# Splitting the last stage's weights on GpSimd in the two stages before it, and loading them as ready pairs

**Trace summary.** One profiled execution on the slowest core, in us unless ns is written; L12 is line 12 of the kernel. 1 busy time (PEld: TensorE's weight loads), 2 busy tenths in 40 slices (PEclk: granted clock), 3 DMA queues, 4 the chain that ended last, 5 costly groups with the idle time before them and its releaser, 6 DMA issues. The chain is left out here.

```text
span 2984.4 us, 38667 instructions
## 1 busy us (share of the span) xinstructions
PE 2717.8 (91%) x13838; PEld 2252.3 (75%) x13838; DVE 1491.6 (50%) x2302; ACT 1040.3 (35%) x1812; POOL 176.6 (6%) x169
## 2 busy tenths in 40 slices
PE   6999999967773879999999999999999989999997
PEld 4787878855553768888778888777888767898985
DVE  6454443338774665665566444456444325422224
ACT  3323232314443343434424444424444321232220
POOL 1000000010000100000011000011000000000000
PEclk9999999988875999999999999999999989999998
DMA  6555454420216455766657666656665545555542
GB/s 202 167 181 166 164 173 129 141 95 29 79 52 224 153 182 175 235 206 196 213 165 239 219 207 205 206 185 210 207 223 187 175 153 159 171 170 162 163 154 97
DMA packets 357083, 508.80 MB, mean 170 GB/s; under 512 B 26624, under 2 KB 208944, under 8 KB 356896
## 3 DMA queue, kind: packets, MB, share of 16 engines
q1 hardware_dynamic: 319728, 466.59, 48.6%
q10 hardware_dynamic: 34496, 31.08, 3.0%
q0 software_dynamic: 2672, 8.66, 0.9%
HBM read 411.92 MB, written 94.31 MB: 170 GB/s over the span
## 5 line engine op out<-in xcount | busy, mean ns | idle before, releaser
L1728 DVE SCALAR_TENSOR_TENSOR p_res<-p_res,p_ps_d 128x512 f32<-128x512 f32 (+1 forms) x340 | 232.3, 686 | 469.6 <-PE p_ps_d L113 463.1
L111 PE MATMUL p_ps_u<-p_xh,p_wh 128*128 128x512 f32 (+1 forms) x1280 | 452.9, 354 | 5.3 <-DVE p_xl L1779 5.3
L112 PE MATMUL p_ps_u<-p_xh,p_wl 128*128 128x512 f32 (+1 forms) x1280 | 451.6, 353 | 0.0
L113 PE MATMUL p_ps_u<-p_xl,p_wh 128*128 128x512 f32 (+1 forms) x1280 | 451.4, 353 | 0.0
L111 PE MATMUL p_ps_d<-p_wh,p_hh 128*128 128x512 f32 (+1 forms) x1088 | 433.2, 398 | 16.5 <-DVE p_res L1728 14.5
L112 PE MATMUL p_ps_d<-p_wh,p_hl 128*128 128x512 f32 (+1 forms) x1088 | 429.5, 395 | 0.0
L113 PE MATMUL p_ps_d<-p_wl,p_hh 128*128 128x512 f32 (+1 forms) x1088 | 428.1, 394 | 0.0
L1642 ACT ACTIVATE p_wh<-p_wst 128x1024 fp32r<-128x1024 f32 x288 | 293.8, 1049 | 269.2 <-PE p_ps_d L113 225.4
L1786 DVE TENSOR_TENSOR p_r<-p_r 128x512 f32<-128x512 f32 (+1 forms) x160 | 95.7, 598 | 462.1 <-ACT p_hh L1672 462.1
L1665 ACT ACTIVATE p_r<-p_ps_u 128x512 f32<-128x512 f32 (+1 forms) x160 | 83.6, 523 | 575.9 <-PE p_ps_u L113 575.9
L111 PEld LDWEIGHTS p_ps_u<-p_xh,p_wh 128*128 128x128 f32 x1280 | 241.4, 189 | 35.4 <-DVE p_xl L1779 6.2
(11 more groups left out here) (156 smaller groups left out, 4266.5 us busy)
## 6 DMA issues: line engine op xcount, KB each, us to landing
p_wl<-wlo_scratch SPq DMA_DIRECT2D x216, 512.0 KB, 5.1
p_wst<-in_w_up SPq DMA_DIRECT2D x128, 512.0 KB, 6.1
p_wst<-in_w_down SPq DMA_DIRECT2D x128, 512.0 KB, 4.7
wlo_scratch<-p_wl SPq DMA_DIRECT2D x72, 512.0 KB, 3.2
p_wst<-in_w_in SPq DMA_DIRECT2D x128, 256.0 KB, 3.4
p_kk<-ks_scratch SPq DMA_DIRECT2D x84, 256.0 KB, 5.9
p_vv<-vs_scratch SPq DMA_DIRECT2D x84, 256.0 KB, 4.7
p_wst<-in_w_out SPq DMA_DIRECT2D x32, 512.0 KB, 5.7
```

What stands on the lines that cost most here:

```text
L111: pe.matmul(out, lhs_hi, rhs_hi, start=first, stop=False, skip_group_check=skip)
L112: pe.matmul(out, lhs_lo, rhs_hi, start=False, stop=False, skip_group_check=skip)
L113: return pe.matmul(out, lhs_hi, rhs_lo, start=False, stop=last, skip_group_check=skip)
L1728: dve.scalar_tensor_tensor(out=acc, in0=acc, scalar=scale, in1=ps_d[:c, d % DB, :], op0=ALU.mult, op1=ALU.add).then_inc(d_free, 1)
```

**Old kernel.**

| what | value |
|---|---|
| median time | 2987.49 us |
| span of the profiled execution | 2984.4 us |
| TensorE busy | 2717.8 us (91%) |
| VectorE busy | 1491.6 us (50%) |
| ScalarE busy | 1040.3 us (35%) |
| GpSimd busy | 176.6 us (6%) |
| DMA | 508.80 MB, mean 170 GB/s |
| the main queue's packets | 48.6% of 16 engines' span |
| last stage, VectorE's remainders (L1755) | 86.1 us in 72 |
| last stage, weight loads | 288 raw units and 216 remainders of 512 KB |

**Task.**

```python
def trunk(x, c_k, c_v, s_gla, s_conv):
    x = layer_norm(x, ln_in_g, ln_in_b)
    mix = token_mixer(x, w_in, ..., w_out, ...)
    x = layer_norm(DEEPNORM_ALPHA * x + mix, ln1_g, ln1_b)
    ff = jnp.square(jax.nn.relu(x @ w_up)) @ w_down          # w_up (1024, 4096), w_down (4096, 1024)
    x = layer_norm(DEEPNORM_ALPHA * x + ff, ln2_g, ln2_b)

def token_mixer(x, w_in, ..., w_out, ...):
    gq, gk, gv, gr, glow, sq, sk, sv, cb, cc, ch = split_cols(x @ w_in)
    go = ...    # gated linear attention, 4 heads, by chunks of 64 tokens, with a state carried along
    so = ...    # stick-breaking attention, 4 heads of 64, strictly causal
    co = ...    # short gated convolution, 256 channels
    return concatenate([go, so, co]) @ w_out, ...            # w_out (1024, 1024)
```

**Modification.** GpSimd now makes both halves of each of the 72 units once: the 8 units of `w_out` and 32 of `w_up` in the first stage, spread over its units of work after the first chunk, the 32 of `w_down` in the second stage, two with each of the first 16 tiles. A unit is loaded (512 KB), copied to the rounded half, subtracted, and the pair of halves is stored to DRAM (1 MB). The first stage has one buffer for this, the second three. The last stage loads a ready pair (1 MB, one DMA) for each of its 288 units into a ring of five; its staging buffers, ScalarE's copies, VectorE's subtractions and the stores of remainders are gone.

```diff
+def weight_units():
+
+    found = {}
+    for x in range(2):
+        for h in range(2):
+            for q in range(2):
+                found[("out", x, h, q)] = len(found)
+    for c in range(D_FF // P // 4):
+        for f in range(4):
+            found[("up", c, f)] = len(found)
+        for h in range(2):
+            for q in range(2):
+                found[("down", c, h, q)] = len(found)
+    return found
+
+
+def load_weight_unit(sp, a, dst, key):
+
+    kind, *w = key
+    if kind == "up":
+        c0 = (w[0] * 4 + w[1]) * P
+        return sp.dma_start(dst.rearrange("p (k f) -> p k f", k=KT), a["w_up"][0].rearrange("(k p) f -> p k f", p=P)[:, :, c0:c0 + P])
+    x, h, q = w
+    src, r0 = a["w_out" if kind == "out" else "w_down"][0], 4 * x + 2 * q
+    return sp.dma_start(dst.rearrange("p (f n) -> p f n", f=2), src.rearrange("(f p) n -> p f n", p=P)[:, r0:r0 + 2, 512 * h:512 * h + 512])
+
...
+        praw, ppair = s.sb("praw", [P, 1024]), s.sb("ppair", [P, 2, 1024], F32R)
...
+
+        halved = [key for key in weight_units() if key[0] != "down"]
+        began = [x for x, st in enumerate(order) if st[0] == "unit"][len(by_chunk[0])]
+        spread, at_, n_half = order[:began], 0.0, 0
+        total = sum(units[st[1]]["n"] if "m0" in units[st[1]] else 512 for st in order[began:] if st[0] == "unit")
+        for st in order[began:]:
+            spread.append(st)
+            if st[0] == "unit":
+                at_ += (units[st[1]]["n"] if "m0" in units[st[1]] else 512) / total
+                if n_half < len(halved) and at_ * (len(halved) + 1) >= n_half:
+                    spread.append(("halve", n_half))
+                    n_half += 1
+        order = spread
+        assert n_half == len(halved)
...
+                elif what == "halve":
+                    n = at[0]
+                    if n:
+                        sp.wait_ge(p_lo, n)
+                        sp.dma_start(wpair_dram[weight_units()[halved[n - 1]]], ppair[:].bitcast(F32)).then_inc(p_out, 16)
+                    load_weight_unit(sp, a, praw[:], halved[n]).then_inc(p_in, 16)
+            sp.wait_ge(p_lo, len(halved))
+            sp.dma_start(wpair_dram[weight_units()[halved[-1]]], ppair[:].bitcast(F32)).then_inc(p_out, 16)
+            sp.wait_ge(p_out, 16 * len(halved))
 
...
+                elif what == "halve":
+                    n = at[0]
+                    pool.wait_ge(p_in, 16 * (n + 1))
+                    if n:
+                        pool.wait_ge(p_out, 16 * n)
+                    pool.tensor_copy(ppair[:, 0, :], praw[:]).then_inc(p_hi, 1)
+                    pool.wait_ge(p_hi, n + 1)
+                    pool.tensor_tensor(ppair[:, 1, :], praw[:], ppair[:, 0, :].bitcast(F32), ALU.subtract).then_inc(p_lo, 1)
...
+        WB = 3
+        praw, ppair = s.sb("praw", [P, WB, 1024]), s.sb("ppair", [P, WB, 2, 1024], F32R)
...
+                if j < len(halved) // 2:
+                    order += [("halve", 2 * j), ("halve", 2 * j + 1)]
...
+
+        def store_halves(sp, n):
+            sp.wait_ge(p_lo, n + 1)
...
+                    n = it[1]
+                    if n >= 2:
+                        store_halves(sp, n - 2)
+                    if n >= WB:
+                        sp.wait_ge(p_lo, n - WB + 1)
+                    load_weight_unit(sp, a, praw[:, n % WB, :], halved[n]).then_inc(p_in[n % WB], 16)
                 elif it[0] == "norm":
                     store_tile(sp, it[1])
+            for n in range(len(halved) - 2, len(halved)):
+                store_halves(sp, n)
+            for q in range(WB):
+                sp.wait_ge(p_out[q], 16 * len([n for n in range(len(halved)) if n % WB == q]))
...
+            for n in range(len(halved)):
+                pool.wait_ge(p_in[n % WB], 16 * (n // WB + 1))
+                if n >= WB:
+                    pool.wait_ge(p_out[n % WB], 16 * (n // WB))
+                pool.tensor_copy(ppair[:, n % WB, 0, :], praw[:, n % WB, :]).then_inc(p_hi, 1)
+                pool.wait_ge(p_hi, n + 1)
+                pool.tensor_tensor(ppair[:, n % WB, 1, :], praw[:, n % WB, :], ppair[:, n % WB, 0, :].bitcast(F32), ALU.subtract).then_inc(p_lo, 1)
...
-    WRING, WSTG, DB = 4, 2, 3
+    WRING, DB = 5, 3
...
-        wst = s.sb("wst", [P, WSTG, 1024])
-        wh = s.sb("wh", [P, WRING, 1024], F32R)
-        wl = s.sb("wl", [P, WRING, 1024], F32R)
+        wp = s.sb("wp", [P, WRING, 2, 1024], F32R)
...
         def wait_halves(eng, u):
 
-            if home[u] == u:
-                eng.wait_ge(wlo_done, made[u + 1])
-            else:
-                eng.wait_ge(whi_done, u + 1)
-                eng.wait_ge(wl_in[u % WRING], came[u])
+            eng.wait_ge(w_arrived[u % WRING], 16 * (u // WRING + 1))
...
             for what, *at in order:
-                if what == "w_load":
+                if what == "w":
...
-                elif what == "w" and home[at[0]] == at[0]:
-                    u = at[0]
-                    sp.wait_ge(wlo_done, made[u + 1])
-                    sp.dma_start(wlo_dram[u], wl[:, u % WRING, :].bitcast(F32)).then_inc(wl_stored[u % WRING], 16)
-                elif what == "w":
-                    u = at[0]
-                    for x in range(WRING):
-                        sp.wait_ge(wl_stored[x], 16 * len([v for v in range(u) if home[v] == v and v % WRING == x]))
-                    kind, no = unit_count[u - WRING]
-                    sp.wait_ge(d_mm if kind == "d" else up_mm, no)
-                    sp.dma_start(wl[:, u % WRING, :].bitcast(F32), wlo_dram[home[u]]).then_inc(wl_in[u % WRING], 16)
+                    if u >= WRING:
+                        kind, no = unit_count[u - WRING]
+                        sp.wait_ge(d_mm if kind == "d" else up_mm, no)
...
             for what, *at in order:
-                if what == "w":
-                    u = at[0]
-                    act.wait_ge(w_loaded[u % WSTG], 16 * (u // WSTG + 1))
-                    if u >= WRING:
-                        kind, no = unit_count[u - WRING]
-                        act.wait_ge(d_mm if kind == "d" else up_mm, no)
-                    act.activation(wh[:, u % WRING, :], wst[:, u % WSTG, :], ACT.Copy).then_inc(whi_done, 1)
-                elif what == "mix":
...
-                if what == "w" and home[at[0]] == at[0]:
-                    u = at[0]
-                    if u >= WRING:
-                        dve.wait_ge(wl_stored[u % WRING], 16 * len([v for v in range(u) if home[v] == v and v % WRING == u % WRING]))
-                    dve.wait_ge(whi_done, u + 1)
-                    dve.tensor_tensor(wl[:, u % WRING, :], wst[:, u % WSTG, :], wh[:, u % WRING, :].bitcast(F32), ALU.subtract).then_inc(wlo_done, 1)
```

More of the change, by code:

```diff
@@ L113, in split_product, with phase_in @@
     return pe.matmul(out, lhs_hi, rhs_lo, start=False, stop=last, skip_group_check=skip)
-def phase_in(nc, a, x_tile, xn_dram, zt_dram, gv_dram, mixt_dram, ks_dram, vs_dram, k_p, v_p, k_s, v_s, lasting):
+def phase_in(nc, a, x_tile, xn_dram, zt_dram, gv_dram, mixt_dram, ks_dram, vs_dram, wpair_dram, k_p, v_p, k_s, v_s, lasting):
     WW = 528
@@ L160, in phase_in @@
         out_st, cs_out = lasting.results, lasting.conv_states
+        p_in, p_hi, p_lo, p_out = S("p_in"), S("p_hi"), S("p_lo"), S("p_out")
         gtiles, n = [], 0
@@ L586, in _, with phase_gla @@
                     mm.then_inc(unit_done, 1)
-def phase_gla(nc, a, zt_dram, gv_dram, mixt_dram, lasting):
+def phase_gla(nc, a, zt_dram, gv_dram, mixt_dram, wpair_dram, lasting):
     GG = [(g * 512, 512) for g in range(SEQ // 512)] + [(SEQ, DEC)]
@@ L642, in phase_gla @@
         on_st = s.sems("on_st", 2)
+        p_in, p_hi, p_lo, p_out = s.sems("p_in", WB), S("p_hi"), S("p_lo"), s.sems("p_out", WB)
+        halved = [key for key in weight_units() if key[0] == "down"]
         def level_blocks(g):
@@ L758, in phase_gla @@
         block = s.stack.enter_context(nc.Block())
+        def store_halves(sp, n):
+            sp.wait_ge(p_lo, n + 1)
+            sp.dma_start(wpair_dram[weight_units()[halved[n]]], ppair[:, n % WB, :, :].bitcast(F32)).then_inc(p_out[n % WB], 16)
         def store_tile(sp, j):
@@ L795, in _ @@
                     sp.dma_start(v[:m, j % VS, :], gv_dram[t:t + m, :]).then_inc(v_in[j % VS], 16)
+                elif it[0] == "halve":
+                    n = it[1]
[4 more added lines that the diff above has]
+                    load_weight_unit(sp, a, praw[:, n % WB, :], halved[n]).then_inc(p_in[n % WB], 16)
                 elif it[0] == "norm":
                     store_tile(sp, it[1])
+            for n in range(len(halved) - 2, len(halved)):
+                store_halves(sp, n)
+            for q in range(WB):
+                sp.wait_ge(p_out[q], 16 * len([n for n in range(len(halved)) if n % WB == q]))
             sp.wait_ge(st_new, len(chunks))
@@ L1130, in _, with phase_tail @@
             pool.memset(qb[:], 0.0).then_inc(consts_set, 1)
```

(51 more changed lines are left out.)

**After the run.** Slower: a run takes 1.4% more time than it did.

The changed kernel takes 3032.82 us (median of 4 runs, 3024.0 to 3035.03), the one before 2987.03 us in the same comparison (2986.3 to 2990.45). The ratio is 1.0144, with a 95% interval of 1.0132 to 1.0156: slower by 1.4%, some 43 us by the ratio and 45.8 us between the medians. The prediction was 2977 us with a range up to 3012 us.

The account below looks back on a forecast made before the run. TensorE was taken to bound input projection and nearly all of the last stage, linear attention being a chain between engines. Last stage -20, input projection +6 and linear attention +4 gave -10 us: 2977 us, range 2948 to 3012.

Parts of the forecast that it names:

- 4 us for linear attention: Linear attention: charge of 4 us, since its DMA has room (share 0.23) but VectorE may be held up a little.
- the forecast gain of 10 us: Whole kernel: -20 + 6 + 4 = -10 us, giving 2977 us; chance of faster 0.50.
- +6 us: Input projection: charge of 6 us, as long turns of the single buffer make SyncE hold back the projection's own weights.
- the forecast 11 to 16: Input projection: a single-buffer turn takes 11 to 16 us, against about 13 us of TensorE work between two units.
- The strongest way to a loss: Input projection: 14.5 us turns stretch 40 units 1.5 us each; last stage regains only 10; about 3017 us; slower 0.30.
- the 20 us: Last stage: TensorE wins 20 us of its idle time, from layer-norm edges and part of the opening's 66 us idle.

**Why the prediction was wrong.**

**The main cause.** The change made the last stage 18 us faster and lost 57 us in linear attention. GpSimd's copies and subtractions of the weights, busy 123 us in that stage, held up VectorE in the very stage whose chain runs through VectorE. Its 346 instructions there took 259.94 us in place of 201.15, and the stretch to the stage's last output 313.5 us in place of 266. With GpSimd's instructions cut to 8 of 1024 columns and all DMA left in place, the stretch was 271.9 us and the kernel 2992.44 us instead of 3032.82; with the DMA cut and GpSimd's work left, 319.7 us and 3033.48 us; with no halving in that stage at all, the kernel took 2973.85 us, below the 2988.2 us of the kernel before.

**The step that failed: 4 us for linear attention.** The prediction gave this stage +4 us, since its DMA had room and "VectorE may be held up a little". The DMA part held for the stretch up to the last output tile: full-size DMA beside small GpSimd work, three units at full width among it, left it 6 us over the old one; it did not hold for the drain (below). The hold was mis-sized: 58.8 us of VectorE's time, 47.5 us of the stretch, where 4 us stood for everything. What the trace before did show was that VectorE was busy in 177.60 of 240 us there, and that TensorE waited 40.9 us for one kind of VectorE's products (`qb`); after, those waits are 65.5 us. TensorE's own matmuls took 8.2 us more of the stretch, at a granted clock of 0.73 instead of 0.79. What the step left out is that an instruction of VectorE with both inputs in SBUF (the main on-chip memory) doesn't run beside these copies and subtractions of GpSimd, but waits for the end of GpSimd's instruction: one product of 1.23 us took 3.25 us.

The Trainium skill states this rule on its page "SBUF — State Buffer", section "Who interferes with whom": a VectorE instruction with two SBUF inputs contends with a GpSimd instruction that reads SBUF, and one with at most one SBUF input outside certain modes doesn't. The trace agrees: products with both inputs in SBUF went from 1216 to 1970 ns, the one with an input in PSUM from 685 to 683 ns. The same page, section "SBUF: two separate sides", calls it an exclusive lock for the whole instruction; the product of 1.23 us ended 1.08 us after GpSimd's subtraction, which agrees with that too.

**The drain was left out.** The stage can't end before the last pairs are made and stored. From its last output tile to the next stage it took 4.0 us before and 13.3 us after: 9 us more that no term of the sum held. Without the hold it would still have stood: with GpSimd's instructions cut the drain was 17.1 us, and the kernel's 2992.44 us was 4 us above the kernel before. So even with nearly all of the hold gone the forecast gain of 10 us was not there.

**Input projection: +6 us was right in size, partly by luck.** Three kernels with the same work in this stage took 646.1 to 646.7 us, 5 to 6 us over the 641.0 of before, and the changed kernel's profile 650.9. The charge was for SyncE: a long turn of the single buffer (load, copy, subtract, store) should hold back the projection's own weights. SyncE did wait for the subtraction, 111.7 us in 14 waits, and the units followed each other every 14.6 us on the mean, inside the forecast 11 to 16. But the weights came no later for TensorE: its waits for their remainders are 2.3 us, 2.5 before. What grew are its waits for the layer norm, from 14.0 to 20.9 us (17.1 to 18.6 in the three others), most of it at one place behind slower transfers. The strongest way to a loss that the prediction named, turns of the single buffer that stretch this stage by 40 us, didn't happen. VectorE was held up here as well (38.4 us more busy time at the same count of 467), and no cost of it shows: TensorE sets this stage (607.12 of 641 us busy), and with GpSimd's instructions cut to 8 columns in this stage, which gave VectorE its time back, the stage took 646.2 us.

**The last stage: the 20 us were right.** It went from 2073.5 to 2055.2 us, and with no halving in linear attention to 2052.7 us. ScalarE's 288 copies and VectorE's 72 subtractions are gone there, and TensorE wins idle time, as the prediction had it. Almost half comes in the opening, where TensorE is far from full: it is busy 116.85 us of the first 165 instead of 105.64, and its 538th matmul of the stage starts at 165.0 us instead of 173.8. Which of the things taken away gave it was not run apart.

**The sum as it should have been:** -18 in the last stage, +5 to +10 in input projection, +48 for the hold and +9 for the drain in linear attention, together 44 to 49 us slower; measured were 45.8 us between the medians, and 48.6 us between the spans of the profiles.

**What to carry to other kernels.**

Before work is moved to an idle GpSimd, look at what VectorE does beside it: if VectorE sets the stage and its instructions take both inputs from SBUF, GpSimd's time is in good part taken from VectorE, and the DMA share and GpSimd's idle time tell nothing of it. The same instructions cost nothing that showed in a stage that TensorE sets and where VectorE is half idle: the 40 units in input projection held VectorE up by 38 us, and the stage took the same 646 us with and without that; only the added DMA or its waits cost some 5 us. So a precomputation is placed by which engine sets the stage; and it should end well before its stage does, or its last units become a drain.

**What the runs showed of the hardware that was not expected.**

- VectorE's two-input instructions and GpSimd's take turns by whole instructions. A 64x1024 product of 1216 ns took 1970 ns on the mean of 8, a 128x1024 one of 1.23 us took 3.25 us in one case. Products that overlapped no GpSimd instruction kept their old time: of 48 of 64x512, 37 took 682 ns on the mean and the 11 that overlapped one 1728 ns. GpSimd pays too: a 1.04 us cast took up to 2.04 us, and a 2.34 us subtraction up to 3.21 us.
- The scan along a row (`tensor_tensor_scan`, 128x512, both inputs in SBUF) is held too: 1212 ns before, and 1664 ns on the mean of 8 in the kernel with small DMA and GpSimd's full work, where three of them took 1.94 to 3.31 us beside GpSimd's instructions.
- Inputs from PSUM escape it: the 128x512 product with `ps_o` took 685 ns before and 683 ns after, and the five of 16 that overlapped a GpSimd instruction took 682 ns.
- TensorE's granted clock in linear attention fell with its busy share: 0.79 at 174.34 of 266 us, 0.73 at 182.58 of 313.5 us, and 0.79 again at 168.28 of 271.9 us with GpSimd's work small. The same 1164 matmuls took 174.34, 182.58 and 168.28 us.
- DMA at 250 GB/s and a share of 0.77 over all of input projection, up from 156 GB/s and 0.49, went with a stage longer by only 5 us (646.1 to 646.7 us in three kernels) to 10 us (650.9 us in one), although the projection's weight loads share the queue.
